# Stick-breaking attention: the sample's suffix sums on GpSimd, the values product ahead of the sample's sum

## The chip, the cores and the metric

The kernel runs on one core of a Trainium2 chip. The metric is the device time of one execution in microseconds (us). Five engines work side by side, each through its own instructions in order, and wait for one another by semaphores: TensorE (PE in the profile; its weight loads are PEld), VectorE (DVE), ScalarE (ACT), GpSimd (POOL) and SyncE (SP), which issues most of the transfers.

## The reference, cut to what matters

The model has two layers and serves a prompt of 512 tokens and a sample of 32 tokens that continues a past of 1024. Layer 0 mixes tokens by stick-breaking attention (16 heads of 64), and only that is touched:

```python
z = jnp.einsum('bqhd,bkhd->bhqk', q_blk, k).astype(jnp.float32) * scale
log_1m_beta = jnp.where(before, jax.nn.log_sigmoid(-z), 0.0)
log_after = lax.cumsum(log_1m_beta, axis=3, reverse=True) - log_1m_beta
weights = jnp.where(before, jnp.exp(jax.nn.log_sigmoid(z) + log_after), 0.0)
return jnp.einsum('bhqk,bkhd->bqhd', weights.astype(v.dtype), v)
```

Each weight needs the sum of softplus(z) over all later keys. Everything else (projections, RWKV-7, cross-attention, feed-forward) is as it was.

## The kernel before, in words

Function `stick_breaking` works through eight pairs of heads, p = 0 to 7, in one stage. In a pair there are five units of scores in PSUM: x0, x1, y0, y1 for the prompt (x and y are key tiles, 0 and 1 the two heads; x0 also holds the sample's new keys in its last 64 columns) and s for the sample against its past, 512 columns: eight tiles of past keys by 64. `PAST_TILES` is 8 and `PAIR_WORDS` is 64.

The order on each engine is written by hand. For a unit u of pair p: VectorE caps the scores (`cap`, line 1162), ScalarE takes exp and log (`exp` 1240, `log` 1245), VectorE forms the softplus (`softplus`, 1173). A softplus is split for the matmuls into a high part by ScalarE (`high_part`, 1250) and a low part by VectorE (`low_part`, line 210). TensorE adds the sums over later keys into the scores (`sum_x` 1079 to 1083, `sum_y` 1092 to 1095), ScalarE makes the weights (`weights`, 1255), and TensorE multiplies them with the values (`values`, 1116).

The sample goes another way. Past keys are stored so that one partition holds eight consecutive keys, one in each tile; the sum over later keys is therefore a suffix sum over the eight tiles, plus a matmul across partitions. `suffixes` on VectorE makes it by doubling: three adds in place, of 448, 384 and 256 columns (line 1189). ScalarE then takes the high part `r_high` of the first 64 columns (line 1296), VectorE the low part `r_low` (line 210), TensorE adds them with `sum_s` (1105, 1106), and VectorE joins the suffixes and the scores in `take_suffix` (1196). ScalarE's `weights_s` (1261) makes the weights of it and TensorE's `values_s` (1128, 1131) the product with the past values, into bank 7 of PSUM, where `values` had put the prompt's product: it waits until ScalarE has copied that out (`copy_out`, 1266). `copy_sample` (1202) copies the sample's product, and only then may the next pair's past keys be transposed there (`turn_past`, 1030, in two halves; VectorE copies the first half at line 1221, ScalarE the second at 1283).

Two rows of that order matter below. On TensorE: `scores_x(p + 1)`, `sum_s(p)`, `values(p)`, `scores_y(p + 1)`, `values_s(p)`, `turn_past(p + 1, 0)`, `turn_past(p + 1, 1)`, `sum_x(p + 1, 0)`. On ScalarE, at the start of the next pair:

```python
exp("x0", p)
if p:
    weights_s(p - 1)
log("x0", p)
if p:
    copy_out(p - 1)
high_part("x0", p)
```

GpSimd clears and fills `q_new` at the start of the stage and has nothing else in it.

Of the kernel before, what the change touches and what calls it, by code (L numbers as in the profile page):

```python
# [19 lines left out]
ALU = mybir.AluOpType  # L20
# [13 lines left out]
PAIRS = D // P  # L34
# [173 lines left out]
def take_low(c, low, full, high):  # L208

    return c.nc.vector.tensor_tensor(low, full, high.bitcast(F32), ALU.subtract)  # L210
# [609 lines left out]
PAST_TILES = PAST // P  # L820
PAIR_WORDS = 2 * DEC
# [134 lines left out]
def stick_breaking(c, q, k, v_rows, v_new, past, o, spaces, v_stored, nxt):  # L956

    nc = c.nc
# [15 lines left out]
    sps, lows, highs = {}, {}, {}  # L974
# [12 lines left out]
    def over_tiles(ap):  # L987
        return ap.rearrange("p (o n) -> p o n", o=1).broadcast_to([P, PAST_TILES, PAIR_WORDS])
# [4 lines left out]
    capped, exp_taken, log_taken, sp_ready, sp_high, sp_split, summed, w_ready = (  # L993
        {u: c.sem(f"{x}_{u}") for u in units} for x in (
            "scores_capped", "exp_taken", "log_taken", "softplus_ready", "softplus_high", "softplus_split", "sums_added", "weights_ready"))
    suffix_added, suffix_taken = c.sem("suffix_added"), c.sem("suffix_taken")
    o_done, o_copied, so_done, so_copied = c.sem("o_done"), c.sem("o_copied"), c.sem("sample_o_done"), c.sem("sample_o_copied")

    with c.stage() as block:
# [12 lines left out]
        def _(pool):  # L1012
            nc.gpsimd.memset(q_new, 0.0).then_inc(cleared, 1)
            pool.wait_ge(cleared, 1)
            for h, r in enumerate(heads):
                nc.gpsimd.tensor_copy(q_new[r, :, h * DEC:(h + 1) * DEC], q[r, :, SEQ:T]).then_inc(queries_padded, 1)

        @block.tensor
        def _(pe):
            mm = nc.tensor.matmul  # L1020
# [12 lines left out]
            def scores_x(p):  # L1033

                if p:
                    pe.wait_ge(w_ready["x0"], p)
                    pe.wait_ge(w_ready["x1"], p)
                for j, a in TILE_AT.items():
                    for h, r in enumerate(heads):
                        mm(zs[f"x{h}"][:, a:a + SEQ - j * P], k[r, p, j * P:(j + 1) * P], q[r, p, j * P:SEQ],  # L1040
                           start=j != 3, stop=False, skip_group_check=True)
                for h in range(2):
                    for a in TILE_AT.values():
                        last = mm(zs[f"x{h}"][:, a:a + P], c.ident_bf[:], c.barred[:], start=False, stop=False, skip_group_check=True)
                for h in range(2):
                    mm(zs["x0"][:, NEW_AT + h * DEC:NEW_AT + (h + 1) * DEC], c.ident_bf[:], c.barred[:, 0:DEC], start=False, stop=False, skip_group_check=True)
                if p == 0:
                    pe.wait_ge(queries_padded, 2)
                mm(zs["x0"][0:DEC, NEW_AT:], k[:, p, SEQ:T], q_new[:, p, :], start=False, stop=False, skip_group_check=True).then_inc(scored["x"], 1)  # L1049
# [48 lines left out]
            def sum_s(p):  # L1098

                if p == 0:  # L1100
                    pe.wait_ge(strict_made, 1)
                pe.wait_ge(sp_split["s"], p + 1)
                z = zs["s"].rearrange("p (t n) -> p t n", t=PAST_TILES)
                for r, x in ((r_high, highs["x0"]), (r_low, lows["x0"])):
                    mm(z, strict, over_tiles(r), start=False, stop=False, skip_group_check=True)
                    last = mm(z, c.neg_ones_r[:], over_tiles(x[:, NEW_AT:]), start=False, stop=r is r_low, skip_group_check=True)
                last.then_inc(summed["s"], 1)

            def values(p):

                for u in ("x0", "x1", "y0", "y1"):
                    pe.wait_ge(w_ready[u], p + 1)
                for j in range(KEY_TILES):
                    for h, r in enumerate(heads):
                        e = es[p % 2][f"x{h}"][:, TILE_AT[j]:TILE_AT[j] + SEQ - j * P] if j else es[p % 2][f"y{h}"]
                        last = mm(c.psum[r, 7, j * P:SEQ], v_rows[:, j, p * P + h * HD:p * P + (h + 1) * HD], e,
                                  start=j == 0, stop=j == KEY_TILES - 1, skip_group_check=True)
                last.then_inc(o_done, 1)
# [19 lines left out]
            for p in range(PAIRS):  # L1138
                turn_past(p, 1)
                sum_x(p, 0)  # L1140
                scores_s(p)
                sum_y(p, 0)
                sum_x(p, 1)
                sum_y(p, 1)
                if p + 1 < PAIRS:
                    scores_x(p + 1)
                sum_s(p)
                values(p)
                if p + 1 < PAIRS:
                    scores_y(p + 1)  # L1150
                values_s(p)
                if p + 1 < PAIRS:
                    turn_past(p + 1, 0)

        @block.vector
        def _(dve):
            def cap(u, p):

                dve.wait_ge(scored[u[0]], p + 1)
                if p >= 2:  # L1160
                    dve.wait_ge(so_done, p - 1)
                nc.vector.tensor_scalar(es[p % 2][u], zs[u], EXP_CAP, None, ALU.min).then_inc(capped[u], 1)  # L1162

            def softplus(u, p):

                dve.wait_ge(log_taken[u], p + 1)
                if p:
                    dve.wait_ge(summed["y" + u[1] if u != "s" else u], p)
                    if u == "x0":
                        dve.wait_ge(summed["s"], p)  # L1170
                    if u == "s":
                        dve.wait_ge(suffix_taken, p)
                nc.vector.scalar_tensor_tensor(out=sps[u], in0=zs[u], scalar=HD ** -0.5, in1=es[p % 2][u],  # L1173
                                               op0=ALU.mult, op1=ALU.max).then_inc(sp_ready[u], 1)

            def low_part(u, p):

                dve.wait_ge(sp_high[u], p + 1)
                take_low(c, lows[u], sps[u], highs[u]).then_inc(sp_split[u], 1)

            def suffixes(p):

                for i in range(3):
                    n, d = (PAST_TILES - 2 ** i) * PAIR_WORDS, 2 ** i * PAIR_WORDS
                    if i:
                        dve.wait_ge(suffix_added, 3 * p + i)
                    else:
                        dve.wait_ge(sp_ready["s"], p + 1)
                    nc.vector.tensor_tensor(sps["s"][:, 0:n], sps["s"][:, 0:n], sps["s"][:, d:d + n], ALU.add).then_inc(suffix_added, 1)
                dve.wait_ge(sp_high["s"], p + 1)  # L1190
                take_low(c, r_low, sps["s"][:, 0:PAIR_WORDS], r_high).then_inc(sp_split["s"], 1)

            def take_suffix(p):

                dve.wait_ge(summed["s"], p + 1)
                nc.vector.scalar_tensor_tensor(out=es[p % 2]["s"], in0=sps["s"], scalar=-HD ** 0.5, in1=zs["s"],
                                               op0=ALU.mult, op1=ALU.add).then_inc(suffix_taken, 1)

            def copy_sample(p):

                dve.wait_ge(so_done, p + 1)
                nc.vector.tensor_copy(o[:, p, SEQ:T], c.psum[:, 7, 0:DEC]).then_inc(so_copied, 1)

            nc.vector.scalar_tensor_tensor(out=strict, in0=c.ident[:], scalar=HD ** 0.5, in1=c.later_r[:].bitcast(F32),
                                           op0=ALU.mult, op1=ALU.add).then_inc(strict_made, 1)
            for u in range(AHEAD):
                split_unit(c, dve, nxt, 0, u)
            for p in range(PAIRS):
                cap("x0", p)
                if p:  # L1210
                    take_suffix(p - 1)
                cap("x1", p)
                softplus("x0", p)
                cap("y0", p)
                if p:
                    copy_sample(p - 1)
                low_part("x0", p)
                dve.wait_ge(past_turned, 2 * p + 1)
                if p:
                    dve.wait_ge(scored["s"], p)  # L1220
                nc.vector.tensor_copy(past_kt[:, 0:512], c.psum[:, 7, :]).then_inc(past_kt_lo, 1)
                softplus("y0", p)
                softplus("x1", p)
                cap("y1", p)
                low_part("y0", p)
                low_part("x1", p)
                softplus("y1", p)
                cap("s", p)
                low_part("y1", p)
                softplus("s", p)  # L1230
                suffixes(p)
            take_suffix(PAIRS - 1)
            copy_sample(PAIRS - 1)

# [2252 lines left out]
```

## Time and profile before

| | us |
|---|---|
| median of 3 runs | 2119.09 (2118.28 to 2122.29) |
| the profiled execution's own time | 2129.55 |
| its span, first to last instruction | 2127.8 |
| the stick-breaking stage, 174 to 336 us of the span | 162 |
| busy in that stage: TensorE, VectorE, ScalarE, GpSimd | 142.3, 117.8, 112.4, 2.5 |
| mean granted TensorE clock in that stage | 0.93 |

Over the span TensorE is busy 95%, VectorE 54%, ScalarE 26%, GpSimd 10%. A timeline row gives the start and the length of one instruction or of several alike in a row, and in brackets how long the engine had been idle before it and what ended that. A row of a table of stretches gives the stretch, its length, each engine's busy time with its count of instructions, the granted TensorE clock as a share of full speed, and what the transfers took.

### The profile page before, as it was taken

How to read it: one execution, taken by the hardware profiler on the slowest of the kernel's cores; microseconds unless marked ns; L12 is line 12 of the kernel's file. 1: busy time of each engine (PE TensorE's matmuls, PEld its weight loads, DVE VectorE, ACT ScalarE, POOL GpSimd, SP SyncE). 2: the span in 40 equal slices, each digit the busy share in tenths (PEclk: the TensorE clock that was granted, in tenths of full speed). 3: DMA queues.
4: the chain of work that ended last, by engine and by line, in shares of the span. 5: the costliest groups of instructions: out<-in, count | busy, mean ns of one | idle time of the engine just before them, and what ended most of it. 6: DMA issues, size and time to landing. Idle time of an engine off the chain costs nothing. (4 is left out here: it accounts for less than half of the span.)

```text
span 2127.8 us, 46659 instructions
## 1 busy us (share of the span) xinstructions
PE 2020.4 (95%) x20636; PEld 1897.4 (89%) x20636; DVE 1143.9 (54%) x1578; ACT 545.7 (26%) x1012; POOL 205.7 (10%) x291
## 2 busy tenths in 40 slices
PE   8998999998999999999999988879999999999998
PEld 8996778996999999998998877668998899999997
DVE  5335775555555555435656744336664565555433
ACT  2004774113110101001236533324222211011111
POOL 5000000100100000110000244420010100000000
PEclk9998999999999999999999999999999999999999
DMA  4234211352232333422221000014351133322322
GB/s 133 81 122 132 61 40 60 123 145 90 70 88 82 87 89 86 113 83 67 60 74 56 17 4 5 4 31 125 110 166 52 52 88 89 89 86 84 88 83 79
DMA packets 299361, 169.77 MB, mean 80 GB/s; under 512 B 10328, under 2 KB 294176, under 8 KB 299200
## 3 DMA queue, kind: packets, MB, share of 16 engines
q1 hardware_dynamic: 294976, 151.25, 24.8%
q10 hardware_dynamic: 4224, 16.12, 1.9%
q8 instruction: 132, 2.16, 0.4%
q14 instruction: 29, 0.24, 0.0%
HBM read 155.94 MB, written 11.41 MB: 79 GB/s over the span
## 5 line engine op out<-in xcount | busy, mean ns | idle before, releaser
L259 PE MATMUL psum<-words_r,weights_high_r 128*128 128x272 f32 (+1 forms) x7808 | 1321.1, 290 | 7.4 <-PEq L179 3.7
L259 PEld LDWEIGHTS psum<-words_r,weights_high_r 128*128 128x128 f32 x7808 | 1117.7, 189 | 19.4 <-issue 15.2
L259 PE MATMUL psum<-words_r,weight_ring_r 128*128 128x272 f32 (+1 forms) x3904 | 829.2, 289 | 0.0
L259 PEld LDWEIGHTS psum<-words_r,weight_ring_r 128*128 128x128 f32 x3904 | 620.6, 190 | 0.0
L205 DVE TENSOR_SCALAR weights_high_r<-weight_ring 128x1024 fp32r<-128x1024 f32 (+1 forms) x258 | 177.9, 690 | 517.6 <-PE psum L259 513.3
L210 DVE TENSOR_TENSOR weight_ring_r<-weight_ring,weights_high_r 128x1024 fp32r<-128x1024 f32 (+1 forms) x264 | 319.3, 1210 | 10.4 <-ACT weights_high_r L350 1.6
L2033 ACT ACTIVATE words<-words 128x544 f32<-128x544 f32 x44 | 29.0, 660 | 448.4 <-DVE words L1951 448.3
L405 POOL TENSOR_TENSOR words<-words,words 128x544 f32<-128x544 f32 x35 | 61.6, 1761 | 781.9 <-ACT words L392 781.9
L2794 PE MATMUL psum<-words 64*64 64x64 f32 (+1 forms) x3168 | 92.6, 239 | 20.0 <-issue 16.9
L2794 PEld LDWEIGHTS psum<-words 64*64 64x64 f32 x3168 | 72.9, 138 | 35.7 <-issue 32.5
L210 DVE TENSOR_TENSOR words_r<-words,words_r 128x544 fp32r<-128x544 f32 (+5 forms) x124 | 88.4, 720 | 10.9 <-ACT words_r L1296 5.0
L382 DVE TENSOR_TENSOR words<-psum,words 128x544 f32<-128x544 f32 x40 | 29.0, 725 | 110.9 <-PE psum L259 110.9
L389 ACT ACTIVATE words_r<-words,vector_columns 128x544 fp32r<-128x544 f32 x32 | 24.1, 752 | 157.8 <-DVE words L382 157.8
L392 ACT ACTIVATE words<-words 128x544 f32<-128x544 f32 x40 | 25.8, 646 | 129.9 <-DVE words L382 129.9
L397 DVE SCALAR_TENSOR_TENSOR words_r<-words,vector_columns,words_r 128x544 fp32r<-128x544 f32 x32 | 55.5, 1745 | 0.0
L2668 DVE TENSOR_TENSOR words<-psum,words 128x256 f32<-128x256 f32 x54 | 20.7, 419 | 63.1 <-PE psum L2794 63.1
L1819 POOL TENSOR_TENSOR words<-words,words 128x544 f32<-128x544 f32 x6 | 8.8, 1467 | 375.8 <-ACT words L1805 375.8
L1173 DVE SCALAR_TENSOR_TENSOR words<-psum,words 128x512 f32<-128x512 f32 (+2 forms) x40 | 31.7, 808 | 12.2 <-ACT words L1245 12.1
L928 ACT COPY words<-psum 128x512 f32<-128x512 f32 x16 | 9.4, 588 | 112.0 <-PE psum L867 112.0
L1162 DVE TENSOR_SCALAR words<-psum 128x512 f32<-128x512 f32 (+2 forms) x40 | 32.1, 805 | 11.0 <-PE psum L1049 5.6
L1240 ACT ACTIVATE words<-words 128x512 f32<-128x512 f32 (+2 forms) x40 | 28.1, 721 | 26.3 <-DVE words L1162 26.3
L1961 DVE TENSOR_TENSOR words<-words,words 128x544 f32 (+1 forms) x44 | 32.0, 726 | 5.0
(344 smaller groups left out, 1975.8 us busy)
## 6 DMA issues: line engine op xcount, KB each, us to landing
weight_ring<-in_ffn_w_gate_up_dram SPq DMA_DIRECT2D x88, 512.0 KB, 3.8
weight_ring<-in_xa_w_kv_dram SPq DMA_DIRECT2D x32, 512.0 KB, 3.9
weight_ring<-in_ffn_w_down_dram SPq DMA_DIRECT2D x32, 448.0 KB, 3.6
weight_ring<-in_sb_w_qkv_dram SPq DMA_DIRECT2D x24, 512.0 KB, 3.8
weight_ring<-in_xa_w_q_dram SPq DMA_DIRECT2D x16, 512.0 KB, 4.0
weight_ring<-in_xa_w_o_dram SPq DMA_DIRECT2D x16, 512.0 KB, 3.8
weight_ring<-in_ffn_w_down_dram SPq DMA_DIRECT2D x16, 512.0 KB, 3.8
weight_ring<-in_sb_w_o_dram SPq DMA_DIRECT2D x8, 512.0 KB, 3.8
```

What stands on the lines that cost most here:

```text
L205: return c.nc.vector.tensor_scalar(high, full, 1.0, None, ALU.mult)
L210: return c.nc.vector.tensor_tensor(low, full, high.bitcast(F32), ALU.subtract)
L259: last = nc.tensor.matmul(c.psum[0:job.m(u), job.bank(q) + h, 0:w], weights[:, k, :], x[:, k, h * w:(h + 1) * w], start=job.opens(u) and k ...
L382: self.c.nc.vector.tensor_tensor(out, psum_of(self.c, self.job, u), out, ALU.add).then_inc(self.c.slot_emptied[self.job.slot(u)], 1)
L397: self.c.nc.vector.scalar_tensor_tensor(out=self.low_part[:, k, :], in0=self.x[:, k, :], scalar=self.gain[:, k:k + 1], in1=self.high_part[ ...
L405: self.c.nc.gpsimd.tensor_tensor(self.total, self.total, self.sq[k % 2], ALU.add).then_inc(self.totalled, 1)
L1162: nc.vector.tensor_scalar(es[p % 2][u], zs[u], EXP_CAP, None, ALU.min).then_inc(capped[u], 1)
L1173: nc.vector.scalar_tensor_tensor(out=sps[u], in0=zs[u], scalar=HD ** -0.5, in1=es[p % 2][u], op0=ALU.mult, op1=ALU.max).then_inc(sp_ready[ ...
L1240: nc.scalar.activation(es[p % 2][u], es[p % 2][u], ACT.Exp, scale=HD ** -0.5).then_inc(exp_taken[u], 1)
L1961: nc.vector.tensor_tensor(full, full, gated[:, i:i + 1, :], ALU.mult).then_inc(multiplied, 1)
L2033: nc.scalar.activation(gated[:, i, :], gated[:, i, :], ACT.Silu).then_inc(silu_taken, 1)
L2794: done = mm(dst[to, b, j, :], lhs(h, p, j)[r], rhs(h, p, j)[r], start=start and j == 0, stop=True, skip_group_check=True)
```

## The change

The three adds of `suffixes` move from VectorE to GpSimd, which runs them for all eight pairs as soon as each pair's softplus s is there. VectorE keeps `r_low` (now `suffix_low`), placed at the head of the next pair, before `cap("x0", p)`. `take_suffix(p - 1)` comes after `cap("x1", p)` where it was before it. On TensorE `values(p)` goes ahead of `sum_s(p)`. ScalarE's order is as it was.

```diff
@@ gpsimd
+            def suffixes(p):
+                for i in range(3):
+                    n, d = (PAST_TILES - 2 ** i) * PAIR_WORDS, 2 ** i * PAIR_WORDS
+                    if i:
+                        pool.wait_ge(suffix_added, 3 * p + i)
+                    else:
+                        pool.wait_ge(sp_ready["s"], p + 1)
+                    nc.gpsimd.tensor_tensor(sps["s"][:, 0:n], sps["s"][:, 0:n], sps["s"][:, d:d + n], ALU.add).then_inc(suffix_added, 1)
+            for p in range(PAIRS):
+                suffixes(p)
@@ tensor
+                values(p)
                 sum_s(p)
-                values(p)
@@ vector
-            def suffixes(p):
...
-                    nc.vector.tensor_tensor(sps["s"][:, 0:n], sps["s"][:, 0:n], sps["s"][:, d:d + n], ALU.add).then_inc(suffix_added, 1)
+            def suffix_low(p):
                 dve.wait_ge(sp_high["s"], p + 1)
                 take_low(c, r_low, sps["s"][:, 0:PAIR_WORDS], r_high).then_inc(sp_split["s"], 1)
...
             for p in range(PAIRS):
+                if p:
+                    suffix_low(p - 1)
                 cap("x0", p)
+                cap("x1", p)
                 if p:
                     take_suffix(p - 1)
-                cap("x1", p)
                 softplus("x0", p)
...
                 softplus("s", p)
-                suffixes(p)
+            suffix_low(PAIRS - 1)
             take_suffix(PAIRS - 1)
             copy_sample(PAIRS - 1)
```

On TensorE, at the end of a pair, the order before is this (`r_high` and `r_low` are the tiles that end in 2084 and 2085, and the two rows of line 1106 add the new keys of x0; line 1116 is `values`, of which the first two of eight products stand):

```order
L1105 MATMUL psum<-words_21376_64_r_2084,words_21504_128_r_2088 128x512
L1106 MATMUL psum<-words_37952_832_r_2073,neg_ones_r 128x512
L1105 MATMUL psum<-words_21440_64_r_2085,words_21504_128_r_2088 128x512
L1106 MATMUL psum<-words_37120_832_r_2072,neg_ones_r 128x512
L1116 MATMUL psum<-words_35584_512_2068,words_21760_4096_158 64x512
L1116 MATMUL psum<-words_36096_512_2069,words_21760_4096_158 64x512
```

and now it is this, from the last three products of `values` (line 1129 of the changed kernel) to `scores_y` (line 1070):

```order
L1129 MATMUL psum<-words_18240_768_2062,words_21760_4096_158 64x256
L1129 MATMUL psum<-words_17408_832_2061,words_21760_4096_158 64x128
L1129 MATMUL psum<-words_18240_768_2062,words_21760_4096_158 64x128
L1118 MATMUL psum<-words_21376_64_r_2084,words_21504_128_r_2088 128x512
L1119 MATMUL psum<-words_37952_832_r_2073,neg_ones_r 128x512
L1118 MATMUL psum<-words_21440_64_r_2085,words_21504_128_r_2088 128x512
L1119 MATMUL psum<-words_37120_832_r_2072,neg_ones_r 128x512
L1070 MATMUL psum<-words_8704_13056_67 128x512 x2
```

The four matmuls of `sum_s` have moved behind the eight of `values`. On VectorE, across the border of two pairs, the order before is this (2083 is the softplus of s, 2066 and 2067 are the working tiles of x0 and x1, 2065 that of s):

```order
L1189 TENSOR_TENSOR words_42368_512_2083<-words_42368_512_2083 128x448
L1189 TENSOR_TENSOR words_42368_512_2083<-words_42368_512_2083 128x384
L1189 TENSOR_TENSOR words_42368_512_2083<-words_42368_512_2083 128x256
L210 TENSOR_TENSOR words_21440_64_r_2085<-words_42368_512_2083,words_21376_64_r_2084 128x64
L1162 TENSOR_SCALAR words_20544_832_2066<-psum 128x832
L1196 SCALAR_TENSOR_TENSOR words_20032_512_2065<-words_42368_512_2083,psum 128x512
L1162 TENSOR_SCALAR words_34816_768_2067<-psum 128x768
L1173 SCALAR_TENSOR_TENSOR words_37120_832_2071<-psum,words_20544_832_2066 128x832
```

and now this:

```order
L210 TENSOR_TENSOR words_21440_64_r_2085<-words_42368_512_2083,words_21376_64_r_2084 128x64
L1175 TENSOR_SCALAR words_20544_832_2066<-psum 128x832
L1175 TENSOR_SCALAR words_34816_768_2067<-psum 128x768
L1202 SCALAR_TENSOR_TENSOR words_20032_512_2065<-words_42368_512_2083,psum 128x512
L1186 SCALAR_TENSOR_TENSOR words_37120_832_2071<-psum,words_20544_832_2066 128x832
```

The three adds are gone from VectorE, and `take_suffix` stands behind both caps.

## Rows read from the trace of the kernel before

**Rows 1.** Timeline of TensorE at the end of one pair: start, length, instructions, [idle].

```profile
255.81 0.50 PE L1105 MATMUL psum<-words_r,words_r 128*128 128x512 f32 x1
...
256.93 2.37 PE L1116 MATMUL psum<-words,words 128*64 128x512 f32 x16
259.23 1.13 PE L1057 MATMUL psum<-words 64*128 64x512 f32 x4
...
260.51 1.12 PE L1128 MATMUL psum<-words,words 128*64 128x32 f32 x32
...
262.14 0.63 PE L1030 MATMUL psum<-ident,words 128*128 128x128 f32 x4 [0.39 <-DVE words L1202]
263.67 0.63 PE L1030 MATMUL psum<-ident,words 128*128 128x128 f32 x4 [0.90 <-DVE words L1221]
264.06 0.48 PE L1079 MATMUL psum<-words_r,later_r 128*128 128x512 f32 x1
```

**Rows 2.** Timeline of VectorE over the same border of two pairs.

```profile
253.04 1.68 DVE L1189 TENSOR_TENSOR words<-words 128x448 f32<-128x448 f32 x3
255.04 0.22 DVE L210 TENSOR_TENSOR words_r<-words,words_r 128x64 fp32r<-128x64 f32 x1 [0.32 <-ACT words_r L1296]
255.92 1.02 DVE L1162 TENSOR_SCALAR words<-psum 128x832 f32<-128x832 f32 x1 [0.66 <-PE psum L1049]
257.04 0.69 DVE L1196 SCALAR_TENSOR_TENSOR words<-words,psum 128x512 f32<-128x512 f32 x1
257.64 0.95 DVE L1162 TENSOR_SCALAR words<-psum 128x768 f32<-128x768 f32 x1
259.21 1.02 DVE L1173 SCALAR_TENSOR_TENSOR words<-psum,words 128x832 f32<-128x832 f32 x1 [0.62 <-ACT words L1245]
...
261.80 0.19 DVE L1202 COPY words<-psum 128x32 f32<-128x32 f32 x1 [0.49 <-PE psum L1131]
261.91 1.02 DVE L210 TENSOR_TENSOR words_r<-words,words_r 128x832 fp32r<-128x832 f32 x1
```

**Rows 3.** Timeline of ScalarE over the same border.

```profile
254.75 0.26 ACT L1296 ACTIVATE words_r<-words 128x64 fp32r<-128x64 f32 x1 [0.44 <-DVE words L1189]
...
257.78 0.61 ACT L1261 ACTIVATE words<-words 128x512 f32<-128x512 f32 x1
258.30 0.88 ACT L1245 ACTIVATE words<-words 128x832 f32<-128x832 f32 x1
259.35 0.59 ACT L1266 COPY words<-psum 128x512 f32<-128x512 f32 x1 [0.17 <-PE psum L1116]
260.27 0.90 ACT L1250 ACTIVATE words_r<-words 128x832 fp32r<-128x832 f32 x1 [0.33 <-DVE words L1173]
```

**Rows 4.** GpSimd's adds elsewhere, by line: ns min/median/max, first and last start.

```profile
L405 POOL TENSOR_TENSOR words<-words,words x35: 1660/1670/2278, 356.1 to 1714.8; 128x544 f32<-128x544 f32 x35
...
L2555 POOL TENSOR_TENSOR words<-words,chunk_decay x9: 618/622/622, 1204.9 to 1384.7; 128x256 f32<-128x256 f32 x9
```

**Rows 5.** Timeline of TensorE at the end of the last pair.

```profile
333.69 1.12 PE L1128 MATMUL psum<-words,words 128*64 128x32 f32 x32 [0.73 <-issue]
```

**Rows 6.** Stretches from sum_x(p, 0) to scores_x(p + 1): length, busy, granted clock, transfers.

```profile
246.32:253.60 7.28, 7.28 (x56) 6.85 (x54) 6.32 (x10) 6.78 (x11) 0.00 (x0) 1.00 0.41 118
282.13:290.57 8.44, 8.44 (x55) 7.89 (x53) 6.51 (x10) 6.81 (x11) 0.00 (x0) 0.85 0.31 91
187.72:200.40 12.68, 12.68 (x54) 11.88 (x53) 7.44 (x11) 6.94 (x11) 0.00 (x0) 0.54 0.23 65
```

**Rows 7.** Stretches that begin with a wait of TensorE, four places of the kernel.

```profile
326.12:332.46 6.34, 4.69 (x16) 2.06 (x18) 1.90 (x4) 1.51 (x4) 0.00 (x0) 0.73 0.00 0
534.45:540.68 6.23, 4.41 (x23) 4.44 (x24) 0.69 (x1) 0.60 (x1) 0.00 (x0) 0.73 0.01 3
986.41:992.70 6.29, 3.52 (x27) 2.98 (x28) 5.35 (x6) 1.37 (x2) 1.65 (x1) 1.00 0.14 42
1662.44:1668.70 6.26, 4.43 (x36) 4.46 (x36) 0.69 (x1) 0.60 (x1) 0.00 (x0) 1.00 0.01 3
```

More of the change, by code:

```diff
@@ L1179, in low_part @@
                 take_low(c, lows[u], sps[u], highs[u]).then_inc(sp_split[u], 1)
-            def suffixes(p):
[L1183 to L1188, printed above, removed]
-                    nc.vector.tensor_tensor(sps["s"][:, 0:n], sps["s"][:, 0:n], sps["s"][:, d:d + n], ALU.add).then_inc(suffix_added, 1)
+            def suffix_low(p):
                 dve.wait_ge(sp_high["s"], p + 1)
```

## The prediction, made before the changed kernel was run

> **What bounds the kernel now.** I read the timelines of the engines over one steady pair of the stick-breaking stage first, side by side, and only then the clock. From one sum_x to the next a pair takes 17.74 us (246.32 to 264.06 [rows 1, 6]). TensorE is what it waits for: from 246.32 until values_s ends it has no idle time in the timeline, and the only two gaps are 0.39 us before the first half of turn_past, ended by copy_sample, and 0.90 us before the second, ended by VectorE's copy of that half [rows 1]. VectorE itself waits in the same stretch: 0.32 us for r_high, 0.66 for the next scores, 0.62 for a log, 0.49 for values_s [rows 2]. So the work that leaves VectorE is not what TensorE stands for. What the reader should see is the way round the border of two pairs: sum_s, take_suffix, weights_s, log x0, copy_out, values_s, copy_sample, turn_past, sum_x. It is a ring through three engines, and today it has a little air in it: copy_out starts 0.17 us after ScalarE is free, because values ends last, and values_s starts 0.57 us after copy_out's end (259.94), because TensorE is still in scores_y [rows 1, 3].
>
> **Part 1: values ahead of sum_s.** TensorE's own sum does not change. sum_s takes its place for 1.12 us (255.81 to 256.93) and values for 2.30 (256.93 to 259.23) [rows 1]. Turned round, values starts at 255.81, sum_s at 258.11 and scores_y at 259.23 as now. take_suffix now starts at 257.04, 0.11 after sum_s's place ends [rows 1, 2]; it will start at 259.34, 2.30 later. Behind it, each step from its row: weights_s starts 0.74 after take_suffix (257.78 now), so at 260.08; ScalarE's order puts log x0 behind it, 0.52 later, at 260.60, for 0.88; copy_out follows without the 0.17 of waiting and, as neighbours on ScalarE do when nothing is waited for, 0.09 before the end of the one ahead (weights_s ends at 258.39, log x0 starts at 258.30), at 261.39, for 0.59, to 261.98 [rows 3]. TensorE took 0.15 from the end of copy_sample (261.99) to the matmul that waited for it (262.14) [rows 1, 2], so values_s starts at 262.13 where it started at 260.51: **1.6 us later**. The air absorbs 0.7 of the 2.30. The rest shows as a new idle gap of TensorE before values_s.
>
> From values_s to the next sum_x stands 3.55 us (260.51 to 264.06 [rows 1]). It is carried along whole if low_part x0 can follow: log x0 ends at 261.48, softplus x0 takes 1.02 and high_part x0 0.90, with 0.04 from engine to engine, to 263.48 [rows 2, 3]; low_part x0 is wanted at 261.91 + 1.6 = 263.5. It just does. Nothing ahead of sum_s in the next pair depends on what was late. So a pair takes 1.6 us more, at seven borders: **+11.3 us**, with 0.1 per border for the two small steps (0.09, 0.15) either way, so 10.6 to 12.
>
> **Part 2: the adds on GpSimd.** VectorE loses 1.68 us of adds per pair [rows 2]. They are 448, 384 and 256 columns, 1088 in all. GpSimd's nearest rows are 1.67 us for 544 columns and 0.62 for 256, and 2.28 at the worst for 544 [rows 4]: by column 3.07, 2.43 and 4.19 ns, so 3.34 us, at least 2.64, at most 4.56. I take 3.34, the row of the larger adds, since two of the three are near it. The adds start at 253.04 as now; r_high and r_low need 0.26 and 0.22 and two handovers of 0.03 [rows 2, 3], so r_low ends at 253.58 + 3.34 = 256.92, and sum_s is due at 258.11: hidden. VectorE meanwhile waits at r_low, with cap x0 queued behind it: cap x0 starts near 256.9 where it started at 255.92, cap x1 follows, and both end (1.02 + 0.95) by 258.8, before take_suffix at 259.34; exp x0 (the same 832 columns as log x0, 0.88) ends by 258.9, before weights_s. So the adds cost nothing as long as they stay under some 3.9 us. At 4.56 they would add 0.7 per border, at most +4.6. What hides them is the 2.30 us that part 1 has put in front of sum_s; without it sum_s, due at 255.81, would wait some 1.2 for them.
>
> **Part 3: the last pair.** No scores follow, and sum_s waits 1.65 us for r_low (6.34 less 4.69 busy, the stretch from 326.12 [rows 7]). Now values fills that wait, but r_low comes 1.66 later (3.34 less 1.68), at about 329.4; sum_s 1.1, take_suffix 0.7, weights_s 0.6, copy_out 0.6 and three handovers give values_s at 332.8 where it stood at 333.69 [rows 5]: -0.9. With slow adds (+1.2) it is +0.3. I take -0.5.
>
> **Part 4: the clock.** This is the term that decides the size. The stretch from sum_x to scores_x takes 7.28 us at full clock. Once, from 282.13, behind the two usual gaps, the granted clock fell to its lower level (1.2 for 2.4 GHz) for part of it: 8.44 us, a price of 1.16. In the first pair, after the long wait for the past keys, it stayed low for nearly all of it: 12.68, a price of 5.40 [rows 6]. So the same two gaps, 1.29 us, already cost the clock at one of the seven borders. After the change TensorE stands 1.6 + 0.39 + 0.90 = 2.9 us, with only values_s and half a turn_past between. Of four single waits of 1.65 to 1.83 us elsewhere two were followed by a mean of 0.73 over some 6 us and two by 1.00 [rows 7]. With more idle time and thinner work than at those four I take a fall at five of the seven borders, each at the middle of the two prices, 3.28: +16.4, less the 1.16 that the profile already holds: **+15.2**. The ends: no more falls than now, 0; seven falls at 5.40, +36.6.
>
> The Trainium skill, "TensorE: Matmul & The Clock Gate", section "HAM oscillation — how this bites in real kernels", warns of idle gaps longer than any here, so by its rule the clock would hold. The stretch from 326.12 speaks against it. Its next section, "A second HAM failure mode: psum-queue depth-cycling", has the clock go back and forth with short idles between groups of matmuls, which the stretch from 282.13 bears out.
>
> **The sum.** +11.3 - 0.5 + 15.2 = **+26 us**. Against the profiled execution, 2129.55, that is 2155.6; it ran 0.5% over the median of 2119.09, and I add the difference to the median: **2145**.
>
> **The rivals.**
>
> *The clock holds*: no more falls than now, since two of the four waits passed without one. +11.3 - 0.5: 2129.9. Chance 0.22.
>
> *The clock stays low long every time*, as in the first pair: +11.3 - 0.5 + 36.6 = +47.4: 2166.5. The short fall at 282.13 speaks against it. Chance 0.13.
>
> *The adds bind*: GpSimd at 4.56 us because VectorE works beside it. Without falls 2134.5, and nearly the forecast with them. VectorE waits just then, so the slow row is unlikely. Chance 0.06.
>
> *Faster*: VectorE, relieved of 1.68 us, closes the two gaps that end on it, 1.29 us a pair: 7 x -1.29 - 0.5 = -9.5: 2109.6. It decides if copy_sample and low_part x0 come late today by VectorE's load. Rows 2 speak against it: VectorE idles 0.49 just before copy_sample. Chance 0.04.
>
> *The ring has more air than the rows show*, so that 2.1 of the 2.30 are absorbed: 0.2 a border, less 0.5, +0.9: 2120.0. It would need ScalarE to pass log x0 and copy_out ahead of weights_s, which its order forbids. Chance 0.05.
>
> **How the numbers follow.** The forecast has 0.50. About 0.2% (4.2 us) is what a measurement can tell from no change: faster 0.04, within it 0.05, slower 0.91. The range runs from 2128, under the case in which the clock holds by what part 1's bounds allow, to 2162, past seven falls at the middle price (10.8 + 23.0 - 1.2 = +32.6) to six at the long one (10.8 + 32.4 - 1.2 = +42.0); outside lie the two cheap rivals and most of the long-clock one.
>
> **What would show it.** Right: an idle gap of some 1.6 us before the first row of values_s, ended by ScalarE's copy_out; log x0 directly behind weights_s; 24 adds on GpSimd, 3.3 us a pair, with VectorE waiting at r_low; borders 17.74 us apart growing to 19.3 where the clock holds and to 20.5 to 25 where it falls. Wrong: values_s without a gap before it (part 1 falls), take_suffix waiting for cap x1 rather than for sum_s (part 2), or a clock at 1.00 through the stage (part 4).

## The result and the profile after

The changed kernel takes 2141.16 us (median of 7 runs, 2129.32 to 2149.18), the kernel before 2121.2 (7 runs, 2113.05 to 2124.14): a ratio of 1.0095, 95% interval 1.0063 to 1.0127. It is slower by 20 us. The forecast was 26 more, at 2145, and the range holds the time. Below, *before* and *after* name the two kernels, and a *fall* is the granted clock of TensorE going to its lower level.

The two profiles alone would have shown nothing. The profiled execution of after is the fastest of its seven, 2129.32 with a span of 2127.6; that of before, 2129.55 and 2127.8, lay above all of its seven. So rows are compared for what a step takes, and medians for what the change costs.

TensorE at the border of two pairs, the timeline of after (it answers to [rows 1]; lines 1118 and 1119 are now sum_s, 1129 values, 1070 scores_y, 1141 values_s, 1043 turn_past, 1092 sum_x, and in the brackets 1208 is copy_sample and 1229 VectorE's copy of the first half of turn_past):

```profile
259.15 0.50 PE L1118 MATMUL psum<-words_r,words_r 128*128 128x512 f32 x1
...
260.27 1.13 PE L1070 MATMUL psum<-words 64*128 64x512 f32 x4
...
263.09 1.13 PE L1141 MATMUL psum<-words,words 128*64 128x32 f32 x32 [1.47 <-issue]
...
264.71 0.63 PE L1043 MATMUL psum<-ident,words 128*128 128x128 f32 x4 [0.38 <-DVE words L1208]
...
266.31 0.63 PE L1043 MATMUL psum<-ident,words 128*128 128x128 f32 x4 [0.97 <-DVE words L1229]
266.69 0.48 PE L1092 MATMUL psum<-words_r,later_r 128*128 128x512 f32 x1
```

A gap of 1.47 us stands where [rows 1] had none; the two old gaps read 0.38 and 0.97, where [rows 1] had 0.39 and 0.90. ScalarE over the same border, which points to the cause (line 1304 r_high, 1269 weights_s, 1253 log, 1274 copy_out; compare [rows 3]):

```profile
257.24 0.26 ACT L1304 ACTIVATE words_r<-words 128x64 fp32r<-128x64 f32 x1 [1.90 <-POOL words L1026]
...
261.10 0.63 ACT L1269 ACTIVATE words<-words 128x512 f32<-128x512 f32 x1 [1.49 <-DVE words L1202]
261.64 0.88 ACT L1253 ACTIVATE words<-words 128x832 f32<-128x832 f32 x1
262.42 0.57 ACT L1274 COPY words<-psum 128x512 f32<-128x512 f32 x1
```

weights_s, log x0 and copy_out follow one another without a wait; copy_out ends at 262.99, values_s starts at 263.09. VectorE over the border (line 1175 cap, 1202 take_suffix, 1186 softplus; compare [rows 2]):

```profile
257.53 0.23 DVE L210 TENSOR_TENSOR words_r<-words,words_r 128x64 fp32r<-128x64 f32 x1 [3.42 <-ACT words_r L1304]
257.67 1.88 DVE L1175 TENSOR_SCALAR words<-psum 128x832 f32<-128x832 f32 x2
260.38 0.69 DVE L1202 SCALAR_TENSOR_TENSOR words<-words,psum 128x512 f32<-128x512 f32 x1 [0.83 <-PE psum L1119]
262.55 1.02 DVE L1186 SCALAR_TENSOR_TENSOR words<-psum,words 128x832 f32<-128x832 f32 x1 [1.48 <-ACT words L1253]
```

VectorE stands 3.42 us at r_low for the adds, caps x0 and x1, and then still waits 0.83 for line 1119, the end of sum_s. The relief of 1.68 us became waiting. GpSimd's three adds of this pair (line 1026):

```profile
254.19 3.02 POOL L1026 TENSOR_TENSOR words<-words 128x448 f32<-128x448 f32 x3 [16.32 <-DVE words L1186]
```

The end of the last pair (compare [rows 5]); its sum_x starts at 324.67, where it was 318.77 before:

```profile
332.79 2.37 PE L1129 MATMUL psum<-words,words 128*64 128x512 f32 x16 [0.78 <-ACT words L1263]
...
338.26 1.93 PE L1141 MATMUL psum<-words,words 128*64 128x32 f32 x32 [1.96 <-ACT words L1269]
```

The groups of TensorE's waits over the whole run, from the table by line (count, then busy time and mean ns of one, then idle time before them): values_s now has 12.2 us of idle time, seven gaps of 1.47 and one of 1.96.

```profile
L1043 PE MATMUL psum<-ident,words 128*128 128x128 f32 x64 | 11.0, 298 | 15.1 <-DVE words L1229 8.5 <-DMA words<-in_cache_sb_k_dram 4.0 <-DVE words L1208 2.6
L1141 PE MATMUL psum<-words,words 128*64 128x32 f32 x256 | 9.8, 232 | 12.2 <-issue 10.3 <-ACT words L1269 2.0
```

From border to border after takes 19.33 us six times (208.69 to 324.67), where before took 17.73 or 17.74 four times of six and 18.08 and 18.90 around its fall of the clock. The stretch table of after, from the second pair to the last (columns as in [rows 6]):

```profile
208.69:332.00 123.31, 106.40 (x919) 81.61 (x917) 81.09 (x117) 90.90 (x144) 17.67 (x19) 1.00 0.16 46
```

In this execution the granted clock is 1.00 throughout that stretch. The forecast had put most of the loss into the clock, so the first question was what the other six executions did. The mean granted clock over the span says a part: it is 0.983 and 0.986 in the two at 2129.32 and 2131.45 us, and 0.974 to 0.979 in the five from 2140 us up.

### The profile page after: what moved, and what is told of

The parts are those of the page before. It is cut to its first block and busy times, and to the rows that moved or that the text cites. A ratio compares the mean times of both kernels' runs of the same rounds, so it can differ in the third digit from the quotient of the medians.

```text
span 2127.6 us, 46659 instructions
## 1 busy us (share of the span) xinstructions
PE 2010.7 (95%) x20636; PEld 1890.3 (89%) x20636; DVE 1130.5 (53%) x1554; ACT 545.1 (26%) x1012; POOL 228.0 (11%) x315
## 5 line engine op out<-in xcount | busy, mean ns | idle before, releaser
L382 DVE TENSOR_TENSOR words<-psum,words 128x544 f32<-128x544 f32 x40 | 29.0, 725 | 109.5 <-PE psum L259 109.5
L2676 DVE TENSOR_TENSOR words<-psum,words 128x256 f32<-128x256 f32 x54 | 20.7, 419 | 62.9 <-PE psum L2802 62.9
L1026 POOL TENSOR_TENSOR words<-words 128x448 f32<-128x448 f32 (+2 forms) x24 | 22.9, 954 | 133.1 <-DVE words L1186 131.8
L1959 DVE TENSOR_TENSOR words<-psum,words 128x544 f32<-128x544 f32 x44 | 31.6, 718 | 3.7 <-ACT words L422 3.7
```

The source lines that it names most:

```text
L382: self.c.nc.vector.tensor_tensor(out, psum_of(self.c, self.job, u), out, ALU.add).then_inc(self.c.slot_emptied[self.job.slot(u)], 1)
L1959: nc.vector.tensor_tensor(two(gated[:, i, :]), c.psum[:, 4 * i:4 * i + 2, 0:HALF], norm.inverse(), ALU.mult).then_inc(c.slot_emptied[2 * i ...
```

## The experiments

The theory: the turned order on TensorE costs 1.6 us a border, and the gap it opens makes the clock fall at some of them. Rivals: the adds on GpSimd bind; or the gap alone is the cost and the clock has no part in it. All times below are medians against runs of the kernel before on the same chip: 2118.95 for the first four kernels, 2119.33 for the last four.

**The changed kernel again**, no edit, to see a slow execution in a profile.

> The changed kernel once more, for a second profile and more times. In the profile of the changed kernel all six measured pairs take 19.33 us from one sum_x to the next (17.73 before), with 1.47 us of idle time before values_s, and the granted clock stays at 1.00 in all of them, in a run of 2129.32 us; other runs took up to 2149 us. Theory (order and clock): the pair is again 19.3 us where the clock holds, and a run that takes 2138 us or more shows the lower clock level in the stick-breaking stage, at pairs of 20.5 us or more. Rival (the rest of the kernel): the stage takes the same time as in the first profile and the longer runs lose their time elsewhere. Time 2130 to 2150 us by both.

2143.68 us (2125.14 to 2146.34), ratio 1.0092 (95% interval, here and below in brackets, [1.0059, 1.0125]); the profiled execution took 2143.7. Its pairs last 24.60, 19.99, 24.48, 20.04, 24.42, 20.05 and 24.38 us. The stretch table of this run, sum_x(p, 0) to scores_x(p + 1) of the second to the fifth pair:

```profile
211.85:219.11 7.26, 7.26 (x55) 6.82 (x53) 6.01 (x9) 7.11 (x12) 0.43 (x1) 1.00 0.40 117
231.84:243.58 11.74, 11.74 (x51) 11.12 (x49) 5.57 (x8) 6.12 (x10) 2.40 (x3) 0.53 0.19 53
256.32:263.58 7.26, 7.26 (x55) 6.82 (x53) 6.00 (x9) 7.11 (x12) 0.44 (x1) 1.00 0.39 114
276.36:288.20 11.84, 11.84 (x51) 11.21 (x50) 5.52 (x8) 6.29 (x10) 2.50 (x3) 0.54 0.18 51
```

From the second pair on, every other pair runs this stretch at the lower level (the first pair, at 24.60, was low behind its long wait for the past keys, as in before). The same table around one fall:

```profile
226.10:229.25 3.15, 1.31 (x38) 1.25 (x38) 2.02 (x4) 2.53 (x5) 0.00 (x0) 1.00 0.02 5
229.30:242.90 13.60, 12.72 (x53) 11.77 (x53) 7.90 (x11) 7.84 (x13) 1.80 (x2) 0.50 0.27 78
242.95:251.25 8.30, 8.30 (x57) 4.79 (x56) 2.80 (x4) 3.44 (x6) 1.03 (x2) 1.00 0.00 0
```

TensorE was busy 1.31 of 3.15 us before the fall, and 12.72 of 13.60 at the clock of 0.50 (1.2 of 2.4 GHz). Its timeline there:

```profile
227.58 1.12 PE L1141 MATMUL psum<-words,words 128*64 128x32 f32 x32 [1.47 <-issue]
...
229.19 1.03 PE L1043 MATMUL psum<-ident,words 128*128 128x128 f32 x4 [0.37 <-DVE words L1208]
231.10 1.08 PE L1043 MATMUL psum<-ident,words 128*128 128x128 f32 x4 [0.88 <-DVE words L1229]
```

The fall stands behind the first two gaps only: the first half of turn_past already takes 1.03 us instead of 0.63, and the third gap comes when the clock is down. Two neighbouring pairs take 44.5 us instead of 2 x 19.33 = 38.7: 5.8 us for a fall, three of them at the seven borders. That settles that the clock takes part, and that the same program runs with falls and without.

How much of one execution's time this is must be read at two places, since the clock of other stages varies too. After the stage, the row of GpSimd's first line 405 stands at 360.13 in after and at 380.78 in this run. Of these 20.7 us the three falls make 17.4 and the first pair 3.6 (24.60, in after 21.04). At a later row, 14.1 us of the 20.7 are left; after:

```profile
360.13 1.66 POOL L405 TENSOR_TENSOR words<-words,words 128x544 f32<-128x544 f32 x1 [25.62 <-ACT words L392]
...
1549.95 1.66 POOL L405 TENSOR_TENSOR words<-words,words 128x544 f32<-128x544 f32 x1 [5.20 <-ACT words L392]
```

And the changed kernel again:

```profile
380.78 1.66 POOL L405 TENSOR_TENSOR words<-words,words 128x544 f32<-128x544 f32 x1 [25.74 <-ACT words L392]
...
1564.09 1.66 POOL L405 TENSOR_TENSOR words<-words,words 128x544 f32<-128x544 f32 x1 [5.21 <-ACT words L392]
```

Between them lies work that the change does not touch; there the clock favoured this run (from 1003 to 1550 us a mean of 0.99, in after 0.97).

**The turned order alone**: the kernel before, its adds still on VectorE.

```diff
-                sum_s(p)
                 values(p)
+                sum_s(p)
```

> The kernel before with one change alone: on TensorE the values product goes ahead of sum_s. The three adds stay on VectorE and take_suffix stays between the two caps. Theory (the turned order is the cause): take_suffix comes 2.3 us later, weights_s, log x0, copy_out and values_s follow it, the gap before values_s is 1.5 us and a pair takes 19.3 us, as in the changed kernel; time 2130 to 2150 us. Rival (GpSimd's adds are the cause): the pair stays at 17.7 us and the time within 4 us of the kernel before.

2142.38 us (2128.39 to 2147.28), 1.0104 [1.0070, 1.0139]: 23.4 us over before, where the changed kernel again has 24.7, without a single add on GpSimd. Its TensorE timeline has the same gap:

```profile
286.60 1.13 PE L1128 MATMUL psum<-words,words 128*64 128x32 f32 x32 [1.47 <-issue]
```

Its pairs take 19.33 except two around one fall, 19.69 and 23.24: 4.3 us for that one. The rival that the adds bind is out.

**The adds alone**: the changed kernel with sum_s ahead of values again.

```diff
+                sum_s(p)
                 values(p)
-                sum_s(p)
```

> The changed kernel with one part undone: sum_s ahead of the values product again. The adds stay on GpSimd. From the profile of the changed kernel r_low ends 3.65 us after softplus s, where it took 2.26 before. Theory (the turned order hides GpSimd, and costs more than it hides): sum_s now waits some 0.9 us for r_low, everything behind it moves by that, the gap before values_s goes, a pair takes 18.6 to 18.7 us; with the last pair 1.3 us longer the stage is 8 us longer than before: 2127 to 2131 us, more only by the clock. Rival (GpSimd's adds cost what the changed kernel costs): 2138 us or more, with pairs of 19.3 us.

2128.36 us (2120.36 to 2129.46), 1.0040 [1.0024, 1.0056]. The gap moves ahead of sum_s and waits for r_low, and values_s has none; TensorE's timeline:

```profile
257.86 0.50 PE L1118 MATMUL psum<-words_r,words_r 128*128 128x512 f32 x1 [0.82 <-DVE words_r L210]
...
262.56 1.12 PE L1141 MATMUL psum<-words,words 128*64 128x32 f32 x32
```

Pairs take 18.64 us, 0.9 over before, and the profile has no falls at borders. The last pair, from its sum_x to values_s, takes 17.48, 2.6 over before and more than the 1.3 expected; seven borders and the last pair make 8.9 of the 9.4 us measured. So GpSimd's slower adds do need a cover; the turned order gives one and costs more than it covers. By the pairs alone the two orders lie 4.8 us apart (seven times 18.64 against 19.33), in the medians on the same chip 15.3: the larger part is not in the length of a pair at full clock.

**weights_s behind the other two on ScalarE**: the changed kernel with the ring's order loosened.

```diff
                 exp("x0", p)
-                if p:
-                    weights_s(p - 1)
                 log("x0", p)
                 if p:
                     copy_out(p - 1)
+                    weights_s(p - 1)
```

> The changed kernel with ScalarE's order altered: log x0 and copy_out ahead of weights_s at the start of a pair. Theory (ScalarE's order carries the delay on): copy_out ends long before take_suffix, weights_s starts as soon as take_suffix is done, values_s 0.8 us after that, so the gap before values_s shrinks from 1.47 to 0.2 to 0.4 us and a pair takes 18.0 us; with the shorter last pair the time is within 4 us of the kernel before. Rival (the gap comes from take_suffix and not from what stands behind it): the gap stays above 1 us, pairs stay at 19 us and the time 10 us or more above the kernel before.

ScalarE and then TensorE in this kernel's timeline:

```profile
256.35 0.90 ACT L1253 ACTIVATE words<-words 128x832 f32<-128x832 f32 x1
257.16 0.57 ACT L1274 COPY words<-psum 128x512 f32<-128x512 f32 x1
257.86 0.63 ACT L1269 ACTIVATE words<-words 128x512 f32<-128x512 f32 x1
...
258.55 1.12 PE L1141 MATMUL psum<-words,words 128*64 128x32 f32 x32 [0.17 <-ACT words L1269]
```

The gap shrinks from 1.47 to 0.17 and a pair to 17.97, as expected. So ScalarE's order made the gap. The time is 2124.83 (2118.57 to 2128.86), 1.0034 [1.0016, 1.0051]: 5.9 us above before, where at most 4 was expected. The 0.23 a border add 1.6, and the last pair is 1.3 shorter (13.59 from its sum_x to values_s, 14.92 before), so 5.6 us are not in these rows. The mean granted clock of the runs points to the clock (median 0.981, before 0.9835), and one border of this profile had a fall (a pair of 19.49); how many the other runs had is not shown.

**The gaps filled**: the changed kernel, with products that nothing reads (`fill`, 128 columns each, into free columns of PSUM) in the gap before values_s and before the second half of turn_past.

```diff
+                if p:
+                    fill(3, 896)
                 turn_past(p, 1)
...
+                if p + 1 < PAIRS:
+                    pe.wait_ge(capped["x1"], p + 2)
+                    fill(6, 2432)
                 values_s(p)
```

> The changed kernel with extra matmuls on TensorE whose results nobody reads: six of 128 columns in the new gap before values_s and three in the gap before the second half of turn_past, 0.22 us each at full clock, into columns of PSUM that hold nothing. They keep TensorE at work where it idled 1.47 and 0.97 us. Theory (the clock falls because of these gaps and makes the spread): the pair stays at 19.3 to 19.6 us, the clock stays at 1.00 through the seven borders in the profile, the median falls from 2142 to between 2126 and 2133 us, with no run above 2138. Rival (the clock falls for another reason): some borders still show the lower level and the median stays at 2138 us or more.

2127.44 us (2119.66 to 2133.59), 1.0040 [1.0024, 1.0056], no run above 2134. TensorE's timeline at a border (line 1151 is `fill`, each of whose products stands as two), and the stretch from the second pair on:

```profile
259.92 1.56 PE L1151 MATMUL psum<-ones,ident 128*128 128x128 f32 x12
...
261.55 1.12 PE L1141 MATMUL psum<-words,words 128*64 128x32 f32 x32
...
263.63 0.83 PE L1151 MATMUL psum<-ones,ident 128*128 128x128 f32 x6
```

```profile
207.16:332.00 124.84, 119.51 (x1031) 94.53 (x1031) 81.06 (x117) 91.53 (x145) 19.10 (x20) 1.00 0.16 46
```

The pairs stay at 19.32 to 19.34, so the fills shorten nothing of the ring; TensorE's busy time in the stretch rises from 106.40 of 123.31 us to 119.51 of 124.84. The kernel lies 8.1 us over before, where after lay 20.0 and 24.7 over it: 12 to 17 us come back with no change to the ring but work in its gaps. The mean granted clock of all runs goes with it: its median is 0.978 in after and 0.977 in the changed kernel again, 0.983 and 0.9835 in before on the two chips, 0.985 here. So what came back is put down to the clock.

**The first wait filled**: the kernel before, with twelve such products while TensorE waits for the past keys of the first pair.

```diff
             scores_y(0)
+            keep_clock(c, 7, 12)
             turn_past(0, 0)
```

> The kernel before with twelve such matmuls alone in the first pair, in the wait of 4.5 us for the past keys, into the bank that this wait leaves empty. Theory (the long low stretch in the first pair comes from this wait): the stretch from sum_x(0, 0) to scores_x(1), 12.68 us at a mean clock of 0.54, shrinks to 8 to 10 us; the time falls by 2 to 5 us to 2114 to 2117 us. Rival (VectorE and ScalarE set that pair's time): the clock rises and the stretch stays above 12 us, the time within 1 us.

2117.34 us (2109.45 to 2120.82), 0.9983 [0.9966, 0.9999], at the upper edge of what was expected. The stretch that took 12.68 at a clock of 0.54 [rows 6] is now, in the same table:

```profile
186.96:194.25 7.29, 7.29 (x57) 6.84 (x55) 6.51 (x10) 7.13 (x12) 0.00 (x0) 1.00 0.42 113
```

5.4 us of that stretch are back, and 2.0 in the median. That the median gains less fits the other profiles: in those that leave this wait as it is, the first pair lost between 1.0 us (20.35 against 19.33, in the kernel with its gaps filled) and the 5.4 of before. No second execution of before itself was profiled.

**Both fills in the kernel before**: the line of the last experiment, and `fill(3)` before `turn_past(p, 1)` at each later border.

> The kernel before with the twelve matmuls of the first wait and, at each later border, three in the 0.90 us gap before the second half of turn_past. No part of the change is in it. Theory (part of the kernel before's own spread, 2110 to 2126 us, is falls at these borders): the median comes to 2110 to 2115 us, below both kernels. Rival: the three extra matmuls delay turn_past where VectorE is early, the pair grows from 17.73 to 17.9 us or more and the median does not fall below 2117.

2111.65 us (2104.17 to 2117.66), 0.9958 [0.9942, 0.9974]: faster than both kernels. The stretch from the second pair on, in this kernel:

```profile
205.66:319.30 113.64, 109.92 (x955) 85.85 (x953) 91.11 (x136) 91.03 (x143) 0.00 (x0) 1.00 0.17 50
```

The pairs stay at 17.73, the first takes 18.78 here and 17.73 in the last experiment. Between this and the last experiment lie 5.7 us in the medians. That these are falls at before's own borders was the theory, and it is not shown: the profile of the last experiment, an execution of 2116.51, has no fall there either, as the same stretch of that profile shows:

```profile
205.66:319.30 113.64, 105.03 (x911) 80.64 (x910) 91.04 (x136) 91.07 (x143) 0.00 (x0) 1.00 0.16 48
```

The mean granted clocks of the two kernels' runs lie close too, with medians of 0.9855 and 0.986.

**GpSimd longer**: the changed kernel with two copies in place, of 448 columns, ahead of the adds.

```diff
+                words = sps["s"][:, 0:(PAST_TILES - 1) * PAIR_WORDS]
+                for i in range(2):
...
+                    nc.gpsimd.tensor_copy(words, words).then_inc(suffix_copied, 1)
```

> The changed kernel with two copies in place of 448 columns ahead of the three adds on GpSimd; they alter no value. In the profile of the changed kernel VectorE waits 0.83 us between cap x1 and take_suffix, so the adds (3.02 us) have 0.8 us of cover left. Theory (the adds are hidden, with that much cover): the copies take 1.3 to 1.6 us, of which 0.5 to 0.8 shows at each border, pairs of 19.8 to 20.1 us, 4 to 6 us more than the changed kernel at equal clock. Rival (cover is wider, the adds never bind): pairs stay at 19.3 us.

GpSimd (line 1027 the copies, 1034 the adds), VectorE's take_suffix (1210) and TensorE's values_s (1149) at one border of this kernel's timelines:

```profile
218.55 1.18 POOL L1027 COPY words<-words 128x448 f32<-128x448 f32 x2 [17.88 <-DVE words L1194]
219.81 3.01 POOL L1034 TENSOR_TENSOR words<-words 128x448 f32<-128x448 f32 x3
...
225.08 0.68 DVE L1210 SCALAR_TENSOR_TENSOR words<-words,psum 128x512 f32<-128x512 f32 x1
...
227.77 1.13 PE L1149 MATMUL psum<-words,words 128*64 128x32 f32 x32 [1.77 <-issue]
```

The copies and the step between lengthen GpSimd's work from 3.02 to 4.27 us, 1.25 more, and the gap before values_s grows from 1.47 to 1.77: 0.95 us were covered, 0.30 show, less than expected. At borders reached at the lower clock nothing shows (1.47). take_suffix now follows the caps without a wait. The time, 2138.2 us (2136.46 to 2142.3), 1.0087 [1.0067, 1.0107], tells nothing of so small a step: this kernel too had falls at every other border of its profile.

## Why the prediction was right, step by step

**Part 1, the turned order: right.** Forecast 1.6 us a border, measured 17.74 to 19.33, 1.59, by the gap before values_s (1.47) and the steps behind it. The chain ran as foreseen: take_suffix, 0.72 to weights_s, log x0, copy_out, values_s. Turning the order alone brought 23.4 us, nearly the whole loss, and loosening ScalarE's order took 1.3 of the 1.47 away. The sign against it, values_s without a gap, did not appear.

**Part 2, the adds hidden: right.** They took 3.02 us, not 3.34. take_suffix waits 0.83 for sum_s, not for cap x1. The cover was put at "some 3.9 us" of adds; the longer GpSimd gives 3.02 + 0.95 = 3.97. Without the cover the forecast was some 1.2 a border, measured 0.9, and the difference is the adds' 0.32.

**Part 3, the last pair: direction right, size off.** From its sum_x to values_s it took 14.92 us before and 13.59 after: -1.33, where -0.5 was taken. The chain itself had given -0.9; the choice of a value nearer to the slow bound was the error, and the shorter adds make a part of the rest. The gain is not the filled wait alone: in before, the eight products of values took 4.07 us in this pair, at the lower clock behind that wait, and in after 2.37.

**Part 4, the clock: the mechanism right, its count and price mis-sized.** The forecast was a fall at five of seven borders for 3.28 us each. The sign named against it, a clock of 1.00, did appear at all seven borders, in the profile of after; it was the wrong sign to name, since another execution of the same kernel fell three times. The runs show none in one execution, three at 5.8 in another, one at 4.3 with the turned order alone. The prices were too low in part because they were read from the stretch behind the border alone: around the fall of 1.16 before's two pairs take 18.08 and 18.90, 1.5 us over two usual ones. The count was read from one profile, which says little of the mean.

One of the four waits that the count leaned on was not like the others. The stretch from 986.41 [rows 7] passed at 1.00, but it holds two waits, and the kernel itself has products that nothing reads (line 325) ahead of both; the timeline of before:

```profile
984.02 2.39 PE L325 MATMUL psum<-ones,ident 128*128 128x128 f32 x20
988.11 1.19 PE L412 MATMUL psum<-words,ones 128*128 128x272 f32 x4 [1.70 <-POOL words L405]
989.13 1.50 PE L325 MATMUL psum<-ones,ident 128*128 128x128 f32 x12
991.70 4.58 PE L1921 MATMUL psum<-words,words 128*64 128x272 f32 x38 [1.07 <-DVE words L2084]
```

Against these profiles five falls are too many and 3.28 us is too low for the turned order; the two errors nearly cancel, which is luck, and so the sum comes near. Parts 1 and 3 measure 7 x 1.59 - 1.33 = +9.8; of the 20.0 us of the result and the 24.7 of the changed kernel again, 10 to 15 are then left for the clock, where +15.2 was forecast. The filled gaps agree: 8.1 us are left with them. This is a difference of medians. How many falls an execution has in the mean, in either kernel, no run shows.

"The clock holds", the first rival at 2129.9, comes out at the time of the profiled execution (2129.32) and is not what the medians show. Its agreement is partly chance: that execution had no fall at a border, but behind the first row of line 405, in work that the change does not touch, it took 1767 us and the changed kernel again 1761. By the Trainium skill, "TensorE: Matmul & The Clock Gate", section "HAM oscillation — how this bites in real kernels", no gap at a border here is long enough for a fall; the changed kernel again, whose longest gap at a border is near 1.5 us and whose clock reads 0.53 behind it, disagrees. What its next section says of short idles between groups agrees with the fall at every other border.

**The base.** That the profiled execution of before lay above its median, and that the difference was to be added to the median, held: 2121.2 over seven runs, 2.1 above the median of three that the forecast used.

**Open.** Why falls come at every other border, why one execution has them and another, with the same gaps, has none, where the 5.7 us between the last two fills of before come from, and the 5.6 us of the loosened order that its pairs do not explain.

## What to carry to other kernels

Work put in front of a step hides what that step waits for, but it makes everything behind the step late as well: follow the chain around to the first engine that has to stand, here through ScalarE's fixed order back to TensorE. Where a gap of TensorE opens, count the clock as a second price, from medians of several runs and with the falls that the kernel already has, since one profile may show none. If a gap cannot be closed, products that nothing reads can give time back: the changed kernel got 12 to 17 us that way, and the kernel before, which has such products in other stages already, gained 0.42%.

## What was not expected of the hardware

The lower clock outlasts the gaps: behind gaps of 1.47 and 0.37 us it stayed at 0.50 for 13.6 us in which TensorE was busy for 12.7. Falls came 44.4 us apart (from 229.3, 273.6 and 318.0), at every other border, and about 41 us apart, again at every other border, with GpSimd made longer; in another execution gaps of the same length passed seven times at 1.00. Runs of after at a mean granted clock of 0.988 and 0.985 over the span took 2125.14 and 2131.57, and of before at the same two 2112.25 and 2117.32: 13 to 14 us apart, while the medians lie 24.7 apart. So a good part of the difference goes with the mean clock. That mean does not tell in which stage the clock was low, so the 13 to 14 are not the price of the order alone, for which the rows give 9.8.
